# Local attention of layer 1: turning the probabilities by plain fp32 products on column halves

**Profile.** How to read it: one execution, slowest core, us unless ns; L and a number is a source line. 1 busy time by engine, 2 the same in 40 slices (tenths; PEclk the granted TensorE clock), 3 DMA queues, 4 the chain that set the end, 5 groups by cost and what they waited for, 6 DMA issues and landing times.

```text
span 2327.3 us, 29639 instructions
## 1 busy us (share of the span) xinstructions
PE 2258.5 (97%) x11342; PEld 1795.0 (77%) x11342; DVE 1410.2 (61%) x1784; ACT 1045.0 (45%) x1644; POOL 985.5 (42%) x674
## 2 busy tenths in 40 slices
PE   5999999999999999999999999999999999999998
PEld 5888755478888888866688677888878888888887
DVE  6256678668885275268845663442876666666665
ACT  5323265488883264357734562222333333333334
POOL 1111188546652138853122121122365555665551
PEclk9999999999999999999999999999999999999999
DMA  8255300010003133220031311132111111111111
GB/s 318 78 154 161 118 1 5 5 34 1 1 1 118 37 130 109 73 73 11 34 103 43 126 37 37 37 118 64 28 54 55 55 55 55 54 46 47 55 55 73
DMA packets 156385, 154.74 MB, mean 66 GB/s; under 512 B 12550, under 2 KB 141620, under 8 KB 154324
## 3 DMA queue, kind: packets, MB, share of 16 engines
q1 hardware_dynamic: 156244, 152.84, 21.1%
HBM read 128.05 MB, written 20.97 MB: 64 GB/s over the span
## 4 chain that ended last, share of the span: by engine, by line
PE 84%; ACT 5%; DVE 4%; issue 3%; POOL 2%; DMA 1%; SPq 0%; ACTq 0%; DVEq 0%; POOLq 0%
PE ps L256 29%; PE ps L3219 15%; PE ps L3236 9%; PE ps L1946 6%; PE ps L1366 3%; PE ps L1377 2%; PE ps L1165 2%; PE ps L2256 2%; PE ps L2239 2%; PE ps L2225 2%; PE ps L1188 2%; PE ps L1175 1%; PE ps L1348 1%; POOL WSL L3136 1%; ACT B_PR L1249 1%
## 5 line engine op out<-in xcount | busy, mean ns | idle before, releaser
L243 POOL TENSOR_TENSOR WL<-WR,WH 128x1024 fp32r<-128x1024 f32 (+2 forms) x71 | 163.9, 2309 | 656.2 <-ACT WH L238 656.0
L256 PE MATMUL ps<-HH,WH 128*128 128x512 f32 (+2 forms) x880 | 279.8, 399 | 0.4 <-issue 0.3
L256 PE MATMUL ps<-HL,WH 128*128 128x512 f32 (+2 forms) x880 | 273.6, 392 | 0.0
L256 PE MATMUL ps<-HH,WL 128*128 128x512 f32 x848 | 263.2, 392 | 0.0
L3449 DVE TENSOR_TENSOR XF<-ps,XF 128x1024 f32<-128x1024 f32 x168 | 201.6, 1220 | 32.5 <-PE ps L3236 25.9
L3219 PE MATMUL ps<-HC,WSH 128*128 128x512 f32 x640 | 197.1, 389 | 0.0
L256 PEld LDWEIGHTS ps<-HL,WH 128*128 128x128 f32 (+2 forms) x880 | 164.0, 186 | 37.7
L256 PEld LDWEIGHTS ps<-HH,WH 128*128 128x128 f32 (+2 forms) x880 | 160.2, 187 | 38.1 <-issue 5.3
L256 PEld LDWEIGHTS ps<-HH,WL 128*128 128x128 f32 x848 | 160.5, 189 | 34.2
L3136 POOL TENSOR_TENSOR WSL<-WSR,WSH 128x512 fp32r<-128x512 f32 x100 | 131.4, 1314 | 107.5 <-ACT WSH L3130 107.5
L3130 ACT ACTIVATE WSH<-WSR 128x512 fp32r<-128x512 f32 x100 | 62.9, 629 | 218.2 <-POOL WSR L3118 218.2
(11 more groups left out here) (460 smaller groups left out, 5309.6 us busy)
## 6 DMA issues: line engine op xcount, KB each, us to landing
WS<-in_w_ffn_in SPq DMA_DIRECT2D x44, 512.0 KB, 5.1
MKW<-in_ada_w SPq DMA_DIRECT2D x32, 512.0 KB, 4.1
spill<-X SPq DMA_DIRECT2D x3, 4096.0 KB, 13.9
OW<-in_w_ffn_out SPq DMA_DIRECT2D x22, 512.0 KB, 3.6
WR<-in_w_in SPq DMA_DIRECT2D x19, 512.0 KB, 3.8
WR<-in_even_w_in SPq DMA_DIRECT2D x17, 512.0 KB, 4.1
AWK<-in_ada_w SPq DMA_DIRECT2D x8, 1024.0 KB, 9.3
X<-spill SPq DMA_DIRECT2D x2, 4096.0 KB, 13.6
```

The source lines that it names most:

```text
L243: pool.tensor_tensor(low[:, :, :], raw[:, :, :], high[:, :, :].bitcast(F32), ALU.subtract).then_inc(*w_low.up(t))
L256: last = pe.matmul(ps[0:w.out, 2 * s + h, :], wt[:, k, :], x[:, k, halves(h)], start=(k == 0 and n == 0), stop=(k == w.kt - 1 and n == len ...
```

**Old kernel.**

- median of 3 runs: 2331.8 us (2325.82 to 2334.76)
- profiled execution, its own time: 2328.58 us
- its span: 2327.3 us
- TensorE busy: 2258.5 us, 97% of the span
- VectorE, ScalarE, GpSimd busy: 1410.2, 1045.0, 985.5 us
- share of the chain: turning of probabilities, values, scores (lines 2239, 2256, 2225): 2% each

**Reference program.**

```python
def windowed_sink_attention(q, k, v, sink, slopes):
    ...
    sc = jnp.einsum('bnqkgd,bnskd->bnkgqs', qb, kb).astype(jnp.float32) * scale + bias
    ...
    m = jnp.maximum(jnp.max(sc, axis=-1, keepdims=True), sink_l)
    p = jnp.exp(sc - m)
    denom = jnp.sum(p, axis=-1, keepdims=True) + jnp.exp(sink_l - m)
    o = jnp.einsum('bnkgqs,bnskd->bnqkgd', (p / denom).astype(v.dtype), vb)
    return o.reshape(b, s, C_HEADS * HEAD_DIM)
```

**Change tried.** The two turning functions no longer use the transpose mode. Each block of 128 x 128 is turned by two plain fp32 products with the identity as the moving operand, each with 64 columns of the block as the stationary operand, and each writes 64 partitions of PSUM. The places in PSUM, the waits and the signals stay as they were.

```diff
 def pe_c_turn(g):
...
             for e in range(2):
                 for p in range(2):
-                    last = pe.transpose(ps[:, 4 + k, rows(2 * e + p)], C_PR[g % 2][:, 2 * p + e, rows(3 - nk + k)], IDENT[:, :])
+                    for half in range(2):
+                        keys = slice((3 - nk + k) * P + half * HD, (3 - nk + k) * P + (half + 1) * HD)
+                        last = pe.matmul(ps[rows(half, HD), 4 + k, rows(2 * e + p)], C_PR[g % 2][:, 2 * p + e, keys], IDENT[:, :],
+                                         start=True, stop=True)
             last.then_inc(*c_turned.up(g, k))
 
     def pe_c_spread(g):
...
         for p in range(2):
-            last = pe.transpose(ps[:, 7, rows(2 + p)], C_RID[g % 2][:, rows(p)], IDENT[:, :])
+            for half in range(2):
+                last = pe.matmul(ps[rows(half, HD), 7, rows(2 + p)], C_RID[g % 2][:, rows(2 * p + half, HD)], IDENT[:, :], start=True,
+                                 stop=True)
         last.then_inc(*c_spread.up(g))
```

**Outcome.** Slower: a run takes 1.7% more time than it did.

The changed kernel took 2368.91 us (median of 4 runs, 2367.07 to 2373.7), the kernel before beside it 2330.31 us. The ratio is 1.0169, interval 1.0143 to 1.0194: 38.6 us slower. The profiled execution took 2369.37 us, its span is 2368.1 us.

A forecast was written before the change was run, and what follows sets the result against it. The prediction took TensorE to bound the kernel between 1020 and 1157 us. Turning adds 46 us and the value group's lost entry wins about 4, a net 42 us more: 2375 us expected, range 2358 to 2396.

The forecast's parts named there:

- TensorE sets the pace, so the cost of turning is paid in full: From 1030 to 1160 us, TensorE is busy 128.87 of 130 us, so any extra cost of turning is paid in full.
- 416 blocks at 110 ns more: Turning of probabilities (352 blocks) and inverse (two in each of 32 steps): some 220 ns a block, not 110; 46 us more.
- The two column halves of the array run side by side: In the turning, records on column halves overlap as in the value products, so a 128-column record costs half of 110 ns.
- bad case: In the turning, the halves do not overlap at all: four records of 118 ns a block cost 150 us more.
- The value group loses its entry: Turning and values now have one mode, so the value group saves 0.13 us in 32 steps, about 4 us.
- Weight loads may fail to hide: In the turning, weight loads, twice as many per column streamed, may add to the net; no size given.
- The net: Whole kernel: 46 us more for turning, about 4 us won at the value group's entry, 42 us more.
- The strongest way to the other side: Turning records near 27 ns, block stays 110 ns, turning and value entries vanish: 9 us less, 2323 us; faster had chance 0.03.

**Why the prediction was right in its sum, and which step failed.**

**TensorE sets the pace, so the cost of turning is paid in full: held.** TensorE is busy 130.00 of 130 us from 1030 to 1160 us in the changed kernel, and the attention grew by 39.96 us, from 141.96 to 181.92, where the whole kernel grew by 38.6.

**The main cause of the slower kernel: a 128 x 128 block that cost 110 ns in the transpose mode costs 220 ns as plain fp32 products.** The prediction put 416 blocks at 110 ns more, 46 us. The groups of the chain measured 38.5 us for the probabilities and 7.0 for the inverse, 45.5. That leaving the mode costs it and not the split is shown by a kernel with plain products at full width: 112 ns a record and two records a block, 225 ns, and 2380.37 us. That it is the columns of the identity and not the loads is shown by a kernel that kept every product and load but streamed half the columns: 29 ns a record in place of 54, and 2330.6 us, no slower than before. The Trainium skill, in "TensorE: Matmul & The Clock Gate", section "Terms", calls the transpose mode four times faster for fp32. By the groups measured here it was about twice as fast (225 against 110 ns for a block), and the measurement decides.

**The two column halves of the array run side by side: held.** The prediction took that from the value products. A record of the changed turning takes 54 ns on average, where one at full width takes 112. With four products of one half issued before those of the other, the stretch in which only one half had work ran at 110 ns a record, and the kernel took 2390.29 us in one run. The prediction's bad case, 150 us for no overlap at all, was not met even by that order, 21.4 us over the changed kernel: the two halves drift apart by some records and still overlap. The 118 ns a record that the bad case took for the full width hold the entry of their group; without it a record measured 112. The Trainium skill, "TensorEngine Tiling (Array Packing)", section "Key Properties", says that different tiles can load and multiply in parallel; the trace agrees, with records of two groups in alternation every 50 to 60 ns.

**The value group loses its entry (what it takes beyond the pace of its records), 0.13 us a step: right in size, wrong in its reason. This is the step that failed, and that the size came out all the same was luck: in the change, mode and tile became common together.** The group of twelve value records went from 1.45 to 1.30 us, 0.15 a step, 4.8 us in all where 4 were forecast. The prediction said that this was because "turning and values now have one mode", and the only modes that it names are transpose and plain. With plain products at full width the mode is common as well, and the values stay at 1.45 us; only with common column halves do they take 1.30. So it is the tile of the array that must not change. With the inverse alone put back into the transpose mode at full width, both the inverse and the values paid 0.15 us again, and the kernel took 2374.51 us. The Trainium skill, in "TensorEngine Tiling (Array Packing)", section "Key Properties", says that a change of the tiling mode drains TensorE; the trace agrees as far as a pause goes: after a change of tile no weight load ran for 0.17 us ahead of the values, and on a common tile the first one started 0.11 us ahead of their matmuls. Whether the 0.15 us are the drain itself or the load of 137 ns that then doesn't hide is not shown.

**Weight loads may fail to hide: they did hide.** A block of keys now has four weight loads where it had one, and a record still took 54 ns, half of the 110 that a value product's record of twice the columns takes. With half the columns and the same loads it took 29 ns. This term is zero.

**The net**: 42 us were forecast. The terms as measured give 45.5 - 4.8 = 40.7, and the attention grew by 39.96, as a wait of 1.05 us of TensorE for VectorE near its end, which the forecast left out, disappeared behind the longer turning. The strongest way to the other side, records of 27 ns and a kernel faster by 9 us, did not come: records of 29 ns were seen only where half of the columns were left out.

**What to carry to other kernels.**

Where TensorE was the limit here, leaving the transpose mode for plain fp32 products with the identity doubled the price of a turn (110 to about 220 ns for a block of 128 x 128), and sharing a tile with the next group gave back only 0.15 us for each change of tile avoided: 45.5 us paid for 4.8. By these numbers one entry pays for about 1.4 blocks (0.15 against 0.11 us). Read entry and pace apart, from two groups of different length of the same line in the chain; a mean of one record (273 ns here, overlapping) tells neither.

**What the runs showed of the hardware that was not expected.**

- The two column halves of the array are not tied to each other's order: with eight records of one half issued ahead of eight of the other, records of the inverse started between the last records of the turning, which stand ahead of them in the program, every 50 to 60 ns, and the order cost 0.71 us a step where more than 2 were expected.
- It is the change of tile, not of mode, that the value group paid for: 1.45 us after plain products at full width and after transposes alike, 1.30 after plain products on the same halves. No run changes the mode alone between two groups on one tile.
- The entry of the turning itself stayed at 0.14 to 0.18 us, the same within rounding, with transposes (1.46 less 12 x 0.110), with plain products at full width (2.88 less 24 x 0.1125) and on halves (2.77 less 48 x 0.0544). In each of them it follows the scores, which use row halves, so its tile changes in each.
